# Moving ScalarE's copies of transposed tiles one place earlier at the seam between the first MLP and the second block

**Profile.** The page is one execution under the profiler, slowest core; times in us unless marked ns, Lnnn a source line. Parts: engine busy times, 40 slices in busy tenths (PEclk is TensorE's granted clock), DMA queues, the critical chain, the costliest instruction groups (busy, mean ns, idle before and its releaser), DMA issues.

```text
span 1626.9 us, 21237 instructions
## 1 busy us (share of the span) xinstructions
PE 1595.9 (98%) x7825; PEld 1328.4 (82%) x7825; DVE 998.2 (61%) x1167; ACT 661.0 (41%) x1091; POOL 480.9 (30%) x279
## 2 busy tenths in 40 slices
PE   8999999999999999999999999999999999999998
PEld 7778888877778888888798898988888888888886
DVE  4454565443467777777655756457446677777775
ACT  5352444342345433443432334463323553344442
POOL 1332000000033777774130000011005027777742
PEclk9999999999999999999999999999999999999999
DMA  6222223422241222325232122234334422223233
GB/s 214 80 90 70 73 65 105 155 78 65 62 144 71 89 89 79 121 84 156 86 104 87 56 79 90 79 132 124 108 92 157 141 86 86 93 79 117 84 117 117
DMA packets 44390, 162.84 MB, mean 100 GB/s; under 512 B 5192, under 2 KB 5536, under 8 KB 43664
## 3 DMA queue, kind: packets, MB, share of 16 engines
q1 hardware_dynamic: 40752, 144.89, 27.1%
q0 software_dynamic: 3552, 16.78, 3.0%
HBM read 157.37 MB, written 4.28 MB: 99 GB/s over the span
## 4 chain that ended last, share of the span: by engine, by line
PE 83%; DVE 6%; issue 4%; DMA 3%; ACT 2%; POOL 1%; DVEq 0%; SPq 0%; ACTq 0%; POOLq 0%
PE banks L1165 25%; PE banks L1166 24%; PE banks L1167 24%; DVE w_lo L1819 2%; DMA w_raw<-in_weights 2%; ACT w_hi L1525 1%; PE banks L1405 1%; PE banks L1487 1%; PE banks L1417 1%; PE banks L1438 1%; PE banks L1456 1%; PE banks L1353 1%; PE banks L1427 1%; PE banks L1319 1%; PE banks L1396 1%
## 5 line engine op out<-in xcount | busy, mean ns | idle before, releaser
L1165 PE MATMUL banks<-act_hi,w_hi 128*128 128x512 f32 (+1 forms) x1088 | 414.0, 381 | 3.3 <-DVE act_lo L1982 2.9
L1819 DVE TENSOR_TENSOR w_lo<-w_raw,w_hi 128x1024 fp32r<-128x1024 f32 x216 | 285.0, 1326 | 211.2 <-ACT w_hi L1525 208.8
L1167 PE MATMUL banks<-act_hi,w_lo 128*128 128x512 f32 (+1 forms) x1088 | 410.2, 377 | 0.0
L1166 PE MATMUL banks<-act_lo,w_hi 128*128 128x512 f32 (+1 forms) x1088 | 410.2, 377 | 0.0
L1525 ACT ACTIVATE w_hi<-w_raw 128x1024 fp32r<-128x1024 f32 x216 | 227.0, 1059 | 252.3 <-DMA w_raw<-in_weights 186.7
L1165 PEld LDWEIGHTS banks<-act_hi,w_hi 128*128 128x128 f32 x1088 | 205.1, 189 | 42.4 <-issue 2.8
L1167 PEld LDWEIGHTS banks<-act_hi,w_lo 128*128 128x128 f32 x1088 | 205.0, 188 | 37.6
L1166 PEld LDWEIGHTS banks<-act_lo,w_hi 128*128 128x128 f32 x1088 | 205.1, 189 | 36.5
L1165 PE MATMUL banks<-w_hi,a_hi 128*128 128x512 f32 x400 | 158.0, 395 | 2.5 <-DVE sums_y L1910 1.1
L1166 PE MATMUL banks<-w_lo,a_hi 128*128 128x512 f32 x400 | 155.9, 390 | 0.0
L1167 PE MATMUL banks<-w_hi,a_lo 128*128 128x512 f32 x400 | 155.7, 389 | 0.0
(11 more groups left out here) (363 smaller groups left out, 2439.2 us busy)
## 6 DMA issues: line engine op xcount, KB each, us to landing
w_raw<-in_weights SPq DMA_DIRECT2D x216, 512.0 KB, 3.6
w_down<-in_weights SPq DMA_DIRECT2D x48, 512.0 KB, 6.4
wide<-share_dram POOLq DMA_DIRECT2D x3, 1024.0 KB, 6.9
x_tok<-in_x SPq DMA_DIRECT2D x4, 512.0 KB, 5.1
w_first<-in_weights SPq DMA_DIRECT2D x4, 512.0 KB, 8.5
x_tok<-in_x POOLq DMA_DIRECT2D x1, 2048.0 KB, 10.4
x_dram<-x_tok POOLq DMA_DIRECT2D x1, 2048.0 KB, 8.0
x_tok<-x_dram POOLq DMA_DIRECT2D x1, 2048.0 KB, 8.6
```

The source lines that it names most:

```text
L1165: pe.matmul(out_ap, lhs[0], rhs[0], start=start, stop=False)
L1166: pe.matmul(out_ap, lhs[0], rhs[1], start=False, stop=False)
L1167: return pe.matmul(out_ap, lhs[1], rhs[0], start=False, stop=stop)
L1819: dve.tensor_tensor(w_lo[:, slot, :], landed(kind, raw), w_hi[:, slot, :], ALU.subtract).then_inc(lo_w, 1)
```

**Old kernel.**

| | before |
|---|---|
| time, median of 3 runs (lowest to highest) | 1633.42 us (1632.17 to 1633.47) |
| profiled execution, its own time | 1628.67 us |
| span of its profile | 1626.9 us |
| TensorE matmul (PE) busy | 1595.9 us, 98% |
| VectorE (DVE) busy | 998.2 us, 61% |
| ScalarE (ACT) busy | 661.0 us, 41% |
| GpSimd (POOL) busy | 480.9 us, 30% |
| mean granted TensorE clock | 0.998 |

**Computes.**

```python
    h = rms_norm(x, norm_mlp[l])
    x = x + jnp.square(jax.nn.relu(h @ w_up[l])) @ w_down[l]
    return rms_norm(x, norm_final)
...
        n = rms_norm_2(h, norm_mix_pre[l])
        proj = jnp.einsum('bsd,de->bse', n, w_in[l])
```

**Patch.**

`turned` gets a switch that leaves out the low parts, and a new step `lowered` is VectorE's half of it. In the loop over the tiles ScalarE's copies of tile tt - 1 stand behind `moments` of tile tt, where they were two steps further (in the next turn, behind `apply`). VectorE's low parts keep their place. The other users of `turned` get a copy followed by its low parts, as before.

```diff
-    def turned(tt, sides=(0, 1)):
+    def turned(tt, sides=(0, 1), lowered_too=True):
         for g in sides:
-            s.add("turned", counts={"hi": 1}, n=tt, half=g, of=s.turned[tt])
+            s.turned[tt, g] = s.add("turned", counts={"hi": 1}, n=tt, half=g, of=s.turned[tt])
+            if lowered_too:
+                lowered(tt, (g,))
+
+    def lowered(tt, sides=(0, 1)):
+        for g in sides:
+            s.add("lowered", n=tt, half=g, of=s.turned[tt], made=s.turned[tt, g].hi)
...
             if tt >= 1:
                 apply("final", tt - 1)
             if tt >= 2:
-                turned(tt - 2)
+                lowered(tt - 2)
             square("final", tt, 1, next(steps), 1)
             s.add("split", splits_lo=coming[tt + 1:tt + 2])
             if tt >= 1:
                 turned_at[tt - 1] = turn2("final", tt - 1)
             moments("final", tt)
+            if tt >= 1:
+                turned(tt - 1, lowered_too=False)
             if tt < 2:
                 s.add("split", splits=coming[tt + 2:tt + 3], splits_lo=[])
         next(steps, None)
         of = []
         s.add("half", of=of, ready=turned_at[0] + turned_at[1], banks_of=(0, 3))
-        turned(2)
+        lowered(2)
         apply("final", 3)
...
-                elif k == "turned":
+                elif k == "lowered":
                     g = st.half
                     b = st.of.banks[g]
-                    dve.wait_ge(hi_made, at(st.hi, turn, 1))
+                    dve.wait_ge(hi_made, at(st.made, turn, 1))
```

**Estimate beforehand.** TensorE, busy 98% of the span, was taken as the bound, so only its waits and clock count. The projection's 2.65 us and the clock's about 0.6 us summed to 3.2 us, or 1630.2 us, range 1628.9 to 1632.0.

**Effect.** Change in run time: -0.35%.

| | before | after |
|---|---|---|
| time, median of 7 runs each | 1633.76 us | 1627.91 us |
| lowest to highest | 1632.17 to 1635.65 us | 1626.61 to 1629.52 us |
| ratio, 95% interval | | 0.9965 (0.9953 to 0.9976) |
| profiled execution's own time | 1628.67 us | 1629.52 us |
| span of its profile | 1626.9 us | 1627.7 us |

The change makes the kernel 5.8 us faster. So the seam has to be compared by itself.

What follows compares the result with a forecast made beforehand.

Steps and rivals of the forecast that it cites:

- VectorE's wait of 2.56 us for ScalarE's copies of tile 0 delays everything up to TensorE: At the seam, VectorE stands 2.56 us for tile 0's copies; moving them starts tile 2's rows 2.0 us earlier.
- a matter of 0.34 us of VectorE's waiting: Tile 1's low parts come right behind tile 2's rows, with 0.34 us of waiting gone.
- Tile 2's rows still take 2.37 us, so the next projection starts 2.65 us sooner: Rows put at 805.5 to 807.9, tile 1's low parts end near 809.2, projection starts near 809.25 instead of 811.9.
- let 0.9 us of the transposes hide under the low parts: Before the next projection, the transposes' own 0.9 us hides under tile 1's low parts.
- The clock, if it stays up, gives back about 0.6 us: If the remaining gap leaves TensorE's clock up, the projection's first products save about 0.6 us more.
- The gap of 0.45 us that remains: TensorE's wait of 2.46 us for tile 2's rows shrinks to a remaining gap of some 0.45 us.
- Later stages simply shift: Stages behind the seam should simply shift.
- The way to a slower time: Copies ahead of a weight split push that chain and the weight stream back, about 1635 us; chance of slower 0.05.

**Why the prediction was right about the cause and wrong about the size.**

**The main cause.** The place is the seam at the end of the first MLP, where four tiles are normed into rows, transposed on TensorE, and copied as high parts (ScalarE) and low parts (VectorE) for the next projection. Before the change ScalarE had the copies of tiles 0 and 1 behind a squaring of a later tile that waits for GpSimd's gain product. VectorE therefore stood 2.56 us before tile 0's low parts, tile 2's normed rows came late, and TensorE stood idle for 2.46 us waiting for them. In two of three traces it then waited another 0.8 us for the low parts of tile 1. Around that idle time its granted clock fell to the lower level in all three (0.50 to 0.51 of full speed). With the copies right behind ScalarE's small steps all these waits are gone. The change moved the kernel from 1633.76 to 1627.91 us (ratio 0.9965, interval 0.9953 to 0.9976; timed again 0.9959, 0.9946 to 0.9973).

The stretch of the seam, read in every trace from GpSimd's first gain product to tile 3's transposes, took 34.59, 36.43 and 36.51 us in three traces of the kernel before and 30.26 and 30.23 us in two of the changed one. The means differ by 5.6 us. The first trace is of an execution of 1628.67 us, below all that were timed beside it; the two others (1634.41 and 1634.7 us) are nearer to the medians, and against them the difference is 6.2 us. Both lie within the intervals of the measured 5.8 and 6.9 us. The seam's gain has three parts, from the second trace of before: the transposes start 2.59 us sooner; from there to the next projection it takes 0.92 instead of 2.02 us, 1.10 us; and the products up to tile 3 take 8.70 instead of 11.18 us, 2.48 us, because the clock stays at the upper level. Some 3.7 us are gained ahead of the projection, most of it waits, and 2.5 us are clock.

**"VectorE's wait of 2.56 us for ScalarE's copies of tile 0 delays everything up to TensorE": right, but half of the story.** The wait is gone, tile 2's rows start 2.07 us sooner (18.72 us behind the first gain product instead of 20.79; the prediction had 2.0), and TensorE's wait before the transposes is gone. But with tile 0's copies alone moved, the seam still took 34.45 us: TensorE waited 2.63 us for the low parts of tile 1 instead, whose copies ScalarE had behind a square that waited 2.92 us for GpSimd. Timed, that kernel kept half of the gain (ratio 0.9978, interval 0.9968 to 0.9987). With tile 1's copies alone moved there was no gain (ratio 1.0003, 0.9985 to 1.002). The prediction took the second tile's copies for a matter of 0.34 us of VectorE's waiting; it moved both, so its sum did not suffer from that.

**"Tile 2's rows still take 2.37 us, so the next projection starts 2.65 us sooner": wrong, it starts 3.7 us sooner** (3.69 by the records, which have its start before the change at 811.98, not at 811.9). This is the first failed step: the cost of the rows was carried over unchanged. The 2.37 us of the kernel before were not the price of the instruction but of meeting GpSimd's gain product, which in the records starts only 0.03 us behind it. Tile 1's rows in the same trace, 0.16 us ahead of GpSimd, took 1.27 us. Before, VectorE started tile 2's rows when the tile's factor came (807.50). In the changed kernel the factor is there before VectorE's own add has ended, so VectorE starts the rows 0.16 us ahead of GpSimd and needs 1.28 us; GpSimd's product is the one stretched, to 2.27 us. When VectorE was made to wait for the end of its own add first, so that GpSimd's product followed 0.05 us behind, the rows took 2.42 us and GpSimd 1.29 us again, and the seam grew by 1.23 us to 31.49 us. That is about the size of the miss: the predicted 2.65 us are 1.0 us short. With the short rows VectorE no longer sets the projection's start, as the forecast had it when it let 0.9 us of the transposes hide under the low parts: the low parts end at 812.79, and the projection starts at 813.16 right behind the transposes, now 1.03 us long. The Trainium skill, "SBUF — State Buffer", section "SBUF: two separate sides", says that the pair of ports which VectorE and GpSimd share is an exclusive lock, kept for the whole instruction by whichever of a VectorE operation with two SBUF inputs and a GpSimd operation starts first, while the other blocks. The traces agree that one of the two keeps its pace and the other is stretched by about 1.0 to 1.1 us; but by the records' start times a lead of VectorE of 0.01 to 0.05 us did not yet win it (15 meetings in nine traces), and 0.16 us did (12 meetings).

**"The clock, if it stays up, gives back about 0.6 us": wrong in size.** This is the second failed step. It was worked out from one trace of the kernel before, in which the low level covered the transposes and only the first products (0.51 and 0.64 in the windows from 810 to 814), and that was the mildest of three. In the other two the clock fell only at the end of the transposes and stayed low for some 5.5 us of products, 2.5 and 2.6 us lost instead of 0.65. That the first trace had the mildest fall was bad luck; to take the size from one trace was the fault. The fall is tied to TensorE's idle time: in the kernel before, with 18 extra products put into that wait, the clock stayed at 1.00 and the products up to tile 3 took 8.72 us, though nothing else at the seam came sooner. The Trainium skill, "TensorE: Matmul & The Clock Gate", section "What's actually happening", says that the clock is set by how busy TensorE has recently been; at the seam the traces agree, with the clock at 1.00 in the four where TensorE never waited over 0.53 us there, and a fall to half speed in or behind the waits of 2.46 to 2.63 us in the other five. The same section says that the hardware watches activity in a window that runs freely and does not start with the kernel, so that the point of change differs from run to run; that fits three traces with one and the same wait and two places of the fall, but no run here shows such a window.

**"The gap of 0.45 us that remains": it did not remain.** With the rows in 1.28 us they were ready (811.60) before the MLP's last product had ended (812.39), and TensorE did not wait at all.

**"Later stages simply shift": right.** From tile 3's transposes to the end the distance between the changed kernel and the first trace of before changes by 0.3 us (from +0.53 to +0.84); but these stages also ran 1.1 and 0.3 us shorter in the second and third traces of before, and 0.6 us shorter in the second one of the changed kernel, so no effect of the change can be told there. The way to a slower time, a later weight stream, did not show: the weight split that now stands behind the copies ended at 804.7, well before VectorE used it at 807.9.

**The sum.** 3.2 us were forecast (1630.2 us) against 5.8 us. The missing 1.0 us of the rows and 1.9 us of the clock (from the two later traces) make 6.1 us, within the interval of both timings. A later round of the kernel before, in which the changed one was not timed, gave a median of 1632.49 us with runs from 1628.42 to 1639.31, so the gain itself may differ by a microsecond or two between rounds. What decides in which execution the clock falls at one place or the other is left open.

**What to carry to other kernels.**

In an engine that works in strict order, put a copy that another engine waits for ahead of the next step that itself waits for a third engine, and do it for every tile: one brake removed alone only exposed the next, a wait of 2.63 us in place of 2.46. Before a term is taken from one trace, ask whether it differs between runs; an instruction that took 2.37 us in one place and 1.27 us in another, and a clock fall beside a wait, are the two kinds of row that do not carry over. A wait of TensorE costs more than its own length where the clock falls around it, here up to 2.5 us of clock on top of some 3.7 us gained ahead of the products.

**What the runs showed of the hardware that was not expected.**

- The clock's fall at one and the same wait cost 0.65 us in one execution of the kernel and 2.5 and 2.6 us in two others, and another fall (200 to 220 us) was absent in one trace of nine, though TensorE's waits there, 0.80 and 1.95 us, were the same in that trace and in five of those with the fall.
- A start 0.1 us later decides which of VectorE's and GpSimd's overlapping products is stretched by 1.0 us: with a lead of 0.01 to 0.05 us in the records VectorE's was the long one (15 of 15), with 0.16 us GpSimd's (12 of 12).
